# A seventh slot for expert weights in the residual's place, which DRAM keeps meanwhile; one gathered row buffer, two product buffers

### What does this kernel compute?

```python
for i in range(DEPTH):                        # DEPTH = 2
    hn = rms_norm(h, norm1_g[i])
    h = h + (rwkv7_time_mix if i % 2 == 0 else conformer_conv)(hn, ...)
    hn = rms_norm(h, norm2_g[i])
    h = h + hierarchical_moe(hn, ...)
return rms_norm(h, final_g)

def hierarchical_moe(h, ...):
    gp = softmax(ht @ w_group + b_group); p_top, g_idx = top_k(gp, 1)
    el_sel = (expert logits of the chosen group)          # 8 of 32
    top_l, e_idx = top_k(el_sel, 2); w_in = softmax(top_l) * p_top
    ...                                                   # gates: T x 32, two nonzero a row
    for each expert e:
        z = silu(ht @ wg[e]) * (ht @ wu[e])               # 1024 -> 256
        acc = acc + gates[:, e] * (z @ wd[e])             # 256 -> 1024
```

### Which lines change?

The ring of weight slots has seven instead of six. The seventh slot's gate and up weights lie in the place of `h`: each tile of `h` is stored to a DRAM tensor (`kept`) once the mixer has made it, the slot is first filled after the normalization has read `h` and the stores have landed, and `h` is loaded back near the end of the expert loop, ahead of `dve_combine`. The seventh slot's down weights take the place that the second `x` buffer, two `y` buffers and `g_row` leave. Gathers are issued with three of them ahead of the loop instead of four, each once the pair before it has been transposed.

```diff
@@ -16,9 +16,9 @@
 F_EXP = 256
 SLOTS = 64
 SLOTS_WHOLE = 4
-RING = 6
+RING = 7
 N_PAIRS = N_EXP // 2
-Y_RING = 4
+Y_RING = 2
 RMS_EPS = 1e-6
 FAR = 60000.0
 LNX_EPS = 64e-5
@@ -108,7 +108,8 @@
             return ctx.enter_context(nc.semaphore(name))
 
 
-        h = sb("h", [P, TT, D])
+        h_place = sb("h", [P, TT * D])
+        h = h_place[:].rearrange("p (t d) -> p t d", d=D)
         ident = sb("ident", [P, P])
         ones = sb("ones", [P, P])
         earlier = sb("earlier", [P, P], bf16)
@@ -139,6 +140,8 @@
 
         rows = [nc.dram_tensor(f"rows{i}", [T, D], fp32, kind="Internal").ap() for i in range(DEPTH)]
 
+        kept = [nc.dram_tensor(f"kept{i}", [P, TT * D], fp32, kind="Internal").ap() for i in range(DEPTH)]
+
         top = Arena(big)
         ring_up, ring_down = [], []
         for j in range(SLOTS_WHOLE):
@@ -150,6 +153,7 @@
         last_region = big.shape[1] - C * T
         ring_up.append(Arena(big, last_region).take(2, C, F_EXP))
         ring_up.append(Arena(conv_w1).take(2, C, F_EXP))
+        ring_up.append(Arena(h_place).take(2, C, F_EXP))
 
         EACH_TILE = tuple((t, t + 1) for t in range(TT))
         TWO_AND_TWO = ((0, TT // 2), (TT // 2, TT))
...
@@ -189,7 +195,6 @@
                 m = Arena(big, stage_base)
                 self.layer = layer
                 self.n_params = 5
-                self.g_row = m.take(D)
                 self.w_route = m.take(C, N_GRP + N_EXP)
                 self.b_route = m.take(N_GRP + N_EXP)
                 self.ss, self.rstd = m.take(TT), m.take(TT)
@@ -197,11 +202,12 @@
                 self.hn = [m.take(D) for _ in range(TT)]
                 rest = Arena(big, hn_at)
                 self.up = ring_up
-                self.down = ring_down + [rest.take(2, D) for _ in range(RING - SLOTS_WHOLE)]
-
-                self.x = [m.take(D) for _ in range(2)]
+                self.down = ring_down + [rest.take(2, D) for _ in range(TT // 2)]
+
+                self.x = m.take(D)
                 hnT_at = m.at
                 self.hnT = m.take(C, T)
+                self.g_row = m.take(D)
                 self.dead_at_end = m.at
 
                 over = Arena(big, hnT_at)
@@ -210,6 +216,8 @@
                 self.z = [m.take(P) for _ in range(2)]
                 self.zT = [m.take(2, SLOTS) for _ in range(2)]
                 self.y = [over.take(D // 2) for _ in range(Y_RING)]
+                self.down.append(over.take(2, D))
+                assert over.at <= self.dead_at_end
                 n = N_GRP + N_EXP
                 self.logits = m.take(TT, n + 4)
                 self.gmax = m.take(TT, 8)
@@ -249,7 +257,9 @@
                 (self.squares, self.rstd_step, self.hn_ready, self.hnT_in_psum,
                  self.hnT_ready) = norm_turns(1 + 2 * layer)
                 self.rows_stored = Turn(moe_rows_stored, 16 * TT * layer)
-                self.x_in = [sem(f"x_in{b}_" + s) for b in range(2)]
+                self.h_stored = Turn(moe_h_stored, 16 * TT * layer)
+                self.h_back = Turn(moe_h_back, 16 * layer)
+                self.x_in = sem("x_in" + s)
                 self.logitsT_in_psum = Turn(moe_logitsT_in_psum, 2 * layer)
                 self.logitsT_ready = Turn(moe_logitsT_ready, TT * layer)
                 self.logits_in_psum = Turn(moe_logits_in_psum, (TT + 1) * layer)
...
@@ -394,6 +404,26 @@
             n, j = m.layer * N_EXP + e, e % RING
             sp.dma_start(m.down[j], a["moe_w_down"][n]).then_inc(m.down_in[j], 16)
 
+        def sp_keep_h(m, mixer, sp, t):
+
+            sp.wait_ge(mixer.mixed, t + 1)
+            sp.dma_start(kept[m.layer][:, t * D:(t + 1) * D], h[:, t, :]).then_inc(m.h_stored.sem, 16)
+
+        def sp_load_into_h(m, sp):
+
+            sp.wait_ge(m.squares.sem, m.squares.by(TT))
+            sp.wait_ge(m.hn_ready.sem, m.hn_ready.by(TT))
+            sp.wait_ge(m.h_stored.sem, m.h_stored.by(16 * TT))
+            sp_load_up(m, sp, RING - 1)
+            sp.wait_ge(m.logitsT_in_psum.sem, m.logitsT_in_psum.by(2))
+            sp_load_down(m, sp, RING - 1)
+
+        def sp_return_h(m, sp, rounds):
+
+            assert max(range(RING - 1, N_EXP, RING)) <= LAST - FREE2
+            sp.wait_ge(m.gate_up_done, FREE2 - 2 + UPS_A_ROUND * rounds)
+            sp.dma_start(h_place[:], kept[m.layer]).then_inc(m.h_back.sem, 16)
+
         def sp_load_both(m, sp, e):
             sp_load_up(m, sp, e)
             sp_load_down(m, sp, e)
@@ -563,7 +593,7 @@
                 act.wait_ge(mixer.mixed, t + 1)
                 if t:
                     act.wait_ge(m.squares.sem, m.squares.by(t))
-                nc.scalar.activation(m.x[0], h[:, t, :], ACT.Square, accum_out=m.ss[:, t:t + 1]).then_inc(m.squares.sem, 1)
+                nc.scalar.activation(m.x, h[:, t, :], ACT.Square, accum_out=m.ss[:, t:t + 1]).then_inc(m.squares.sem, 1)
 
             def root(t):
                 rstd = m.rstd[:, t:t + 1]
@@ -603,9 +633,8 @@
                 nc.scalar.activation(m.hn[t], m.hn[t], ACT.Copy, scale=m.rstd[:, t:t + 1]).then_inc(m.rows_scaled.sem, 1)
             logits(2)
             act.wait_ge(m.squares.sem, m.squares.by(TT))
-            for b in range(2):
-                nc.scalar.activation(m.x[b].rearrange("p (c s) -> p c s", c=C), ones[:].unsqueeze(1).broadcast_to([P, C, P]),
-                                     ACT.Copy, scale=0.0).then_inc(m.exp_ready.sem, 1)
+            nc.scalar.activation(m.x.rearrange("p (c s) -> p c s", c=C), ones[:].unsqueeze(1).broadcast_to([P, C, P]),
+                                 ACT.Copy, scale=0.0).then_inc(m.exp_ready.sem, 1)
 
         def dve_moe_norm(m, mixer, dve):
 
@@ -785,6 +814,8 @@
                                             start=(i == 0 and n == 0), stop=(i == TT * 2 - 1 and n == 1))
             last.then_inc(m.slots_in_psum, 1)
 
+        GATHERS_AHEAD = 3
+
         def pool_moe(m, pool):
             pool.sem_inc(m.z_ready, FREE2)
             pool.sem_inc(m.gate_up_done, FREE2)
@@ -813,13 +844,13 @@
 
                 def gather(p):
 
-                    if p >= 2:
-                        pool.wait_ge(m.xT_in_psum, ROWS_A_ROUND * r + rows_of(p - 2))
+                    if p >= 1:
+                        pool.wait_ge(m.xT_in_psum, ROWS_A_ROUND * r + rows_of(p - 1))
                         pool.sem_inc(pool_tick)
                     nc.gpsimd.indirect_dma_start(
-                        m.x[p % 2], None, rows[m.layer],
+                        m.x, None, rows[m.layer],
                         bass.IndirectOffsetOnAxis(ap=m.gather_at[:, p:p + 1].bitcast(u32), axis=0),
-                        bounds_check=T - 1, oob_is_err=False).then_inc(m.x_in[p % 2], 16)
+                        bounds_check=T - 1, oob_is_err=False).then_inc(m.x_in, 16)
 
                 def scatter(e):
 
@@ -836,7 +867,7 @@
                     pool.sem_inc(m.y_free)
 
 
-                for p in range(4):
+                for p in range(GATHERS_AHEAD):
                     gather(p)
                 pool.wait_ge(m.slot_step, TABLE_STEPS * r + SCATTER_TABLE)
                 pool.sem_inc(pool_tick)
@@ -844,8 +875,8 @@
                 for e in range(N_EXP):
                     if e + 1 < N_EXP:
                         scatter(e + 1)
-                    if e % 2 == 0 and e // 2 + 4 < N_PAIRS:
-                        gather(e // 2 + 4)
+                    if e % 2 == 0 and e // 2 + GATHERS_AHEAD < N_PAIRS:
+                        gather(e // 2 + GATHERS_AHEAD)
                     scattered(e)
                 pool.sem_inc(m.round_done, 1)
             return rounds
@@ -860,9 +891,9 @@
 
                 def columns(p):
 
-                    pe.wait_ge(m.x_in[p % 2], 16 * (N_PAIRS // 2) * r + 16 * (p // 2 + 1))
+                    pe.wait_ge(m.x_in, 16 * N_PAIRS * r + 16 * (p + 1))
                     pe.wait_ge(m.xT_ready, ROWS_A_ROUND * r + (FREE1 + (rows_of(p - 1) if p else 0)))
-                    wide = m.x[p % 2].rearrange("p (f c) -> p c f", c=C)
+                    wide = m.x.rearrange("p (f c) -> p c f", c=C)
                     for c in range(C):
                         last = nc.tensor.transpose(bank[c // 4][:, (c % 4) * P:(c % 4 + 1) * P], wide[:, c, :], ident[:])
                         if p == 0 and c == C // 2 - 1:
@@ -1005,6 +1036,7 @@
         def dve_combine(m, dve, t, picks=(0, 1)):
             for k in picks:
                 if t == 0 and k == 0:
+                    dve.wait_ge(m.h_back.sem, m.h_back.by(16))
                     dve.wait_ge(m.first_pick_in, 16)
                 if k or t:
                     dve.wait_ge(m.back_in[t].sem, m.back_in[t].by(16))
@@ -2354,19 +2386,24 @@
             sp_moe_params(moe[0], sp)
             sp_load_both(moe[0], sp, 3)
             sp_load_up(moe[0], sp, 0)
+            for t in range(2):
+                sp_keep_h(moe[0], rw, sp, t)
             sp.wait_ge(rw.mix_freed.sem, rw.mix_freed.by(1))
             sp_load_down(moe[0], sp, 0)
             sp.wait_ge(rw.mix_freed.sem, rw.mix_freed.by(2))
```

(25 more changed lines are left out.)

### What did one profiled run look like?

The page is one execution under the profiler, slowest core; times in us unless marked ns, Lnnn a source line. Parts: engine busy times, 40 slices in busy tenths (PEclk is TensorE's granted clock), DMA queues, the critical chain, the costliest instruction groups (busy, mean ns, idle before and its releaser), DMA issues.

```text
span 1263.3 us, 29580 instructions
## 1 busy us (share of the span) xinstructions
PE 1140.4 (90%) x12684; PEld 621.6 (49%) x12684; DVE 512.2 (41%) x918; ACT 408.3 (32%) x797; POOL 218.2 (17%) x230
## 2 busy tenths in 40 slices
PE   5999999999999989999977885999999999978880
PEld 3455556555555644555533444544544555544440
DVE  6655554553555412511111105799942511111115
ACT  5334435444344321411111114555442321111112
POOL 2000000000000002122211110588702122211110
PEclk9999999999999999999999998999999999999995
DMA  5011101011012156799999986316401799999975
GB/s 172 3 53 61 40 20 57 6 54 40 20 57 87 55 210 249 261 409 425 424 427 425 425 354 241 118 66 250 167 0 49 308 403 426 425 424 426 426 323 224
DMA packets 53698, 271.96 MB, mean 215 GB/s; under 512 B 16546, under 2 KB 19746, under 8 KB 36416
## 3 DMA queue, kind: packets, MB, share of 16 engines
q1 hardware_dynamic: 41248, 240.67, 47.6%
q0 software_dynamic: 10880, 21.00, 4.5%
q10 hardware_dynamic: 1440, 8.39, 1.7%
HBM read 263.73 MB, written 23.07 MB: 227 GB/s over the span
## 4 chain that ended last, share of the span: by engine, by line
PE 63%; DMA 18%; DVE 10%; ACT 3%; issue 2%; SPq 2%; POOL 2%; ACTq 0%; POOLq 0%; DVEq 0%
PE psum L1348 14%; PE psum L900 11%; DMA big<-in_moe_w_gate_up_dram 10%; PE psum L1849 9%; PE psum L1510 6%; PE psum L913 5%; DVE psum L2286 5%; DMA conv_w<-in_moe_w_gate_up_dram 3%; DMA big<-in_moe_w_down_dram 2%; POOL big L2075 2%; PE psum L867 1%; PE psum L1499 1%; PE psum L1627 1%; PE psum L1651 1%; PE psum L2103 1%
## 5 line engine op out<-in xcount | busy, mean ns | idle before, releaser
L900 PE MATMUL psum<-big 128*64 128x256 f32 x1728 | 215.3, 393 | 36.9 <-DMA big<-in_moe_w_gate_up_dram 26.3
L1348 PE MATMUL psum<-big 128*128 128x512 f32 x384 | 190.4, 616 | 2.8 <-issue 2.3
L900 PEld LDWEIGHTS psum<-big 128*64 128x64 f32 x1728 | 119.8, 139 | 117.9 <-DMA big<-in_moe_w_gate_up_dram 37.3
L979 DVE TENSOR_TENSOR big<-big,psum 128x128 f32<-128x128 f32 x64 | 18.4, 288 | 324.3 <-ACT big L941 324.3
L828 POOL DMA_INDIRECT chosen<-big x64 | 63.7, 995 | 350.0 <-ACT big L951 163.2
L913 PE MATMUL psum<-big 128*64 128x512 f32 x512 | 120.9, 593 | 2.1 <-DMA big<-in_moe_w_down_dram 1.5
L1849 PE MATMUL psum<-big 128*128 128x512 f32 x256 | 114.4, 599 | 0.8 <-ACT big L2230 0.8
L1692 ACT COPY big<-psum 128x512 f32<-128x512 f32 (+1 forms) x112 | 68.6, 649 | 117.0 <-PE psum L1510 115.1
L801 POOL TENSOR_SCALAR big<-big 128x1024 f32<-128x1024 f32 x4 | 11.4, 2854 | 538.8 <-PE psum L508 538.7
L2075 POOL TENSOR_TENSOR big<-big 128x512 f32<-128x512 f32 x76 | 96.7, 1273 | 34.6 <-ACT big L2212 24.1
L2125 PE MATMUL psum<-big,conv_w 128*128 128x512 f32 x224 | 96.5, 592 | 0.0
(11 more groups left out here) (260 smaller groups left out, 1320.7 us busy)
## 6 DMA issues: line engine op xcount, KB each, us to landing
big<-in_moe_w_gate_up_dram SPq DMA_DIRECT2D x46, 2048.0 KB, 30.9
big<-in_moe_w_down_dram SPq DMA_DIRECT2D x64, 1024.0 KB, 30.3
conv_w<-in_moe_w_gate_up_dram SPq DMA_DIRECT2D x10, 2048.0 KB, 35.4
big<-in_moe_w_gate_up_dram SPq DMA_DIRECT2D x16, 1024.0 KB, 26.3
big<-in_rwkv_w_rkv_dram SPq DMA_DIRECT2D x24, 512.0 KB, 4.0
conv_w<-in_conv_w_pw_dram SPq DMA_DIRECT2D x8, 1024.0 KB, 5.1
big<-chosen ACTq DMA_DIRECT2D x6, 1024.0 KB, 9.3
big<-in_rwkv_w_o_dram SPq DMA_DIRECT2D x4, 1024.0 KB, 8.6
```

Of the source, the lines that this page charges most:

```text
L900: last = nc.tensor.matmul(o[half * SLOTS:(half + 1) * SLOTS, 0:F_EXP].rearrange("p (u f) -> p u f", u=2), m.xT[e // 2 % 2][:, c, (e % 2) * ...
L1348: last = nc.tensor.matmul(bank[b], m.w[:, n, c, :], x[:, c, :], start=(c == 0), stop=(c == C - 1))
```

### What were the times without the change?

| | us |
|---|---|
| median of 3 runs (all: 1265.28, 1265.82, 1268.4) | 1265.82 |
| span of the profiled execution, first to last instruction | 1263.3 |
| TensorE busy (share of the span) | 1140.4 (90%) |
| VectorE busy | 512.2 (41%) |
| ScalarE busy | 408.3 (32%) |
| GpSimd busy | 218.2 (17%) |
| DMA on the chain of waits | 18% of the span |

### Did it help?

The edit hardly moved the run time (+0.41%).

| | before | after |
|---|---|---|
| median, 20 runs each (us) | 1265.80 | 1270.59 |
| span of the profiled execution (us) | 1263.3 | 1271.4 |
| ratio after to before, 95% interval | | 1.0041 (1.0031 to 1.005) |

The kernel became slower by 0.41%, about 5 us; a gain, to 1258 us, had been forecast. The DMA engines moved 280.35 MB instead of 271.96: the difference, 8.39 MB, is four times the residual.

What follows compares the result with a forecast made beforehand. It took the expert loops to be bound by weight arrival, with DMA full at 425 GB/s. Filling idle routing time gained 9.5 us, less 2 for the single row buffer: about 7.5 us, so 1258 us, range 1250 to 1267.

Steps and rivals of the forecast that it cites:

- Only bytes that move before the stream of weights begins are gained: Expert loops: each ends when its weight stream ends, so only earlier bytes gain; a seventh slot lets 3 MiB more travel.
- The idle DMA time of the routing can be filled at no cost: Routing of both layers: idle DMA time of 8.4 and 6.1 us, less the residual's stores, leaves 5.9 and 3.6, 9.5 gained.
- The other side: Before the loops: extra stores and slot's load delay row stores and first gather, 5 us a layer, about 1270 us; chance 0.15.
- The single row buffer costs 1 us a layer: Loop start: second gather issued late, TensorE starts the second pair some 2 us late; 1 us a layer lost, 2 in all.
- The residual's return lands before the combine needs it: End of the expert loops: 2 MiB queue behind the last down weights, DMA busy 0.28 of the time, landing in time.
- Two product buffers suffice: Expert loops: two product buffers are enough, since a scatter is far shorter than two experts; no cost booked.

### Why was the prediction wrong?

The main cause: the seventh slot's 3 MiB of weights travel in the very stretch in which the last row stores and the first gather, short transfers that everything waits for, are in flight, and delay them; and the residual's own moves cost more than nothing. The kernel went from 1265.8 to 1270.6 us (ratio 1.0041), where a gain of 7.5 us was forecast. In each layer the start is the time from the mixer's last product to the first transpose of gathered rows, the loop runs from there to the last down product, and the tail from there to the first addition onto the residual. In the two layers together the loops got 11.1 us shorter, the starts 13.0 us longer and the tails 4.2 us longer. The parts, each from kernels that differ in this part, by the ratios to the kernel before and, in brackets, by the sum of starts, loops and tails in the traces:

- Storing the residual and loading it back, on the kernel before: +7.0 us (+6.8).
- The seventh slot on top of that, with two row buffers kept and two product buffers: -4.8 us (-4.5). In the loops it gave 7.65 and 7.26 us, 14.9 together; in the starts it took 5.36 and 5.19, 10.6 together.
- The second row buffer taken away: +3.0 us (+3.8).

They add to the measured +5.2 us (+6.1; the medians differ by 4.8). The intervals of the ratios are some 0.1 to 0.17% to either side, so each part, as a difference, is known to about 2 to 2.5 us.

The moves alone don't explain the loss: with the residual neither stored nor loaded back the changed kernel took 1265.5 us (ratio 1.0003 to the kernel before), so it was level with it and not faster. Leaving them out there gave back 4.8 us and not 7.0; in that kernel the slot's loads also began 6 to 8 us earlier.

Now the steps of the forecast.

**Only bytes that move before the stream of weights begins are gained: held.** With the slot's loads issued behind the first gather the loops went back to 229.0 and 229.9 us, about as long as with six slots (229.2 and 228.6), and the time rose to 1274.4 us.

**The idle DMA time of the routing can be filled at no cost: this is the step that failed.** The forecast counted 8.4 and 6.1 us of idle DMA time, took off 5.0 us for the residual's stores and booked the other 9.5 us as gain. The 14.5 us of room did become 14.9 us of shorter loops (with two row buffers kept), but 10.6 us of them were paid back in the starts, a term that the sum had put at nothing. Before the change the last row store landed within 7.9 us, some 2 us ahead of the first gather, which waited for the routing on VectorE. After it, the last row store of layer 0 was issued at 516.58 us into engines that were busy with 2 MiB of weights queued before it and soon with the slot's 3 MiB behind it, and landed 14.62 us later (in layer 1, 16.03). The first gather now waited for it, so the start grew from 21.93 to 27.61 and from 20.70 to 28.03 us. With the slot's loads behind the first gather it was 22.8 us in both layers, which shows that those loads are the greater cause; the rest, about 1 and 2 us, is the residual's stores. Waiting with the slot's loads until the row stores had landed didn't help (ratio 1.0043): the first gather then took 9.64 us instead of 4.34.

**The other side, a late first gather at 5 us a layer and 1270 us with a chance of 0.15: the mechanism came true.** The slot's part of it measured 5.36 and 5.19 us. That the time came so near as well is in part luck, because this case did not hold the 4.2 us of longer tails.

**The single row buffer costs 1 us a layer, as after its start each pair has two experts' time for its gather: too small.** Put back alone, the second buffer gave the changed kernel 3.0 us by the times, with 2.85 and 0.98 us in the loops, where 2 had been forecast; the times alone, known to 2 us, wouldn't tell the two apart. While the DMA engines are full a gather takes 10.5 to 12 us, not the 4.3 us at the start of the loop, so TensorE waited 21 times for gathers, 37.2 us in all, of which 13.6 are the first gathers of the two layers. Little of the rest is a loss, because it replaces waits for gate and up weights: those fell from 34.3 us to 2.2 us. A wait's total tells who comes last, not what its removal would bring.

**The residual's return lands before the combine needs it: true, and yet not free.** The combine waited for the loaded products, not for the residual, which had landed 21.4 us after its issue at 741.85. But the return and the next stage's convolution weights kept the engines full while layer 0's last products were scattered: the last scatter took 6.17 us instead of 2.77, and the tail grew from 8.61 to 12.39 us. Without the residual's moves the scatter took 3.29 and the tail 9.13 us. In layer 1, where no convolution weights follow, the tail grew by 0.4 us. The forecast read the DMA's idle share of layer 1's end and took it for both layers. On the kernel before, the residual's moves cost 2.7 us in the starts, where the forecast had 5.0 us for the stores, and 4.1 us in the tails, where it had nothing.

**Two product buffers suffice: held.** In layer 0's end the last copy waited for a scatter (from 753.02, 7.76 us), but the last product itself was finished only at 760.5 us and the copy began at 760.91, so this cost 0.4 us. In the loops nothing of it shows: with two product buffers and two row buffers the slot shortened them by 7.65 and 7.26 us, against the 7.4 us that 3 MiB take at 425 GB/s.

The Trainium skill, page "DMA: Bandwidth & Descriptors", section "Queues, rings and completion order", states that each DMA engine goes round robin between the queues for which it has work, a packet at a time. The trace agrees where both queues had work in layer 0: between 522 and 528 us the weights' queue moved 137 packets and 2.10 MB, the row stores' queue 135 packets and 0.49 MB. In layer 1, from 1004 to 1010 us, it was 142 and 139 packets. (From 518 to 522 us it was 87 and 111.) At equal counts the bytes go by the size of a packet, here 15.3 KB against 3.6 KB, so the row stores got a fifth of the engines' time, and their 1.05 MB took until 531 us. The same page, section "Issuing engines are not separate DMA queues", says that transfers started by different engines interleave on the same 16 DMA engines; the delayed row stores (issued by GpSimd) beside SyncE's weights are a case of it.

What stays open: whether holding the slot's loads back and giving the row stores and the gather larger packets, or the hardware queue that carries the weights, would keep the 14.9 us of the loops without the 10.6 us of the starts; that was not tried. Nor was a later return of the residual in layer 0, behind the last scatter.

### What carries over to other kernels?

Idle DMA time is not worth its bytes where a short transfer that everything waits for is in flight; beside a deep queue of weights a 0.5 MiB store or gather ahead of a loop took 10 to 16 us here instead of 3 to 8. Before filling a gap, look at what ends the gap: if it is a store or a gather, add its slowed time to the sum first. And a buffer made free by moving other data out pays for both moves: here 7 us for the moves against 4.8 us from the slot.

### What did the runs show of the hardware?

- A gather of 128 rows of 4 KB landed in 3.4 to 4.5 us with the DMA engines nearly idle, in 9.6 to 9.8 us beside 3 MiB of weights, and in 10.5 to 12 us in the loop at 425 GB/s.
- Two row stores on the software queue beside a filled hardware queue got 17.1% of the engines' time between 516 and 531 us, against 81.0%. In the middle of it, 522 to 528 us, the two queues moved 135 and 137 packets, of 3.6 and 15.3 KB each.
- TensorE was busy for 0.62 us of 530 to 535 us, and its granted clock was 0.81 there and 0.51 from 535 to 540 us, the 1.2 GHz level; in the kernel before, where TensorE was busy for over 4.3 of every 5 us from 515 to 540 us, it stayed at 1.00. Eight transposes took 1.97 us there and 1.16 us at full clock.
- The mixer of layer 0 ended between 506.1 and 511.7 us in the eight traces. One and the same product of it, ahead of everything that the variants change (their first store of the residual is issued at 479 us), already began anywhere between 451.6 and 457.2 us. Spans of single traces therefore differ by over 5 us for reasons outside the change, as much as the measured difference; starts, loops and tails are what can be compared.
